# Scaling of the DeltaNet tiles: one VectorE operation each for values and keys, decay of the state on GpSimd

## The edit

The values' scaling by beta (`vb`) and the transposed keys' scaling (`kt`) move from ScalarE, four operations of one head each, to VectorE, one 128x512 operation each with the factor broadcast. In the 14 tiles before the own ones, beta is folded into the exponent (`gln` = log beta + gcum), so `N` is one multiplication. `r` no longer adds `vb`; TensorE adds it by four more products per tile in `vnew`. The state's decay moves to GpSimd (`kept`), and VectorE adds the new part in one operation. The rest of the diff, left out here, is semaphore counts and the tiles' allocation.

```diff
+                    raw_beta = sm[:, :, R_B:R_B + H]
+                    gs.do(nc.vector.scalar_tensor_tensor(out=gln[:, :, :], in0=raw_beta, scalar=-1.0, in1=raw_beta, op0=ALU.mult, op1=ALU.min))
...
+                    gs.do(nc.vector.scalar_tensor_tensor(out=gln[:, :, :], in0=sm[:, :, R_B:R_B + H], scalar=0.0, in1=gln[:, :, :],
+                                                        op0=ALU.min, op1=ALU.subtract))
...
+                    gs.do(nc.vector.tensor_tensor(gln[:, :, :], gln[:, :, :], gcum[:, :, :], ALU.add))
...
+                    ga.do(nc.scalar.activation(beta[:, :, :], gln[:, :, :], ACT.Exp))
...
-                    "dve": ("kn N LT", "kn qn N at LT"),
-                    "act": ("sq ln rn vb D", "sq ln rnq rn EG vb D attT"),
+                    "dve": ("kn vb N LT", "kn qn vb N at LT"),
+                    "act": ("sq ln rn D", "sq ln rnq rn EG D attT"),
                     "pool": ("X", "X Dq qd")},
-            MID: {"pe": ("E F Z1 E2 F2 Z2 E4 kT Z3",) * 2, "dve": ("Z1 Z2 Z3",) * 2, "act": ("E F E2 F2 E4 kt",) * 2, "pool": ("", "")},
+            MID: {"pe": ("E F Z1 E2 F2 Z2 E4 kT Z3",) * 2, "dve": ("Z1 Z2 kt Z3",) * 2, "act": ("E F E2 F2 E4",) * 2, "pool": ("", "")},
...
+            def decay(t):
+
+                if t:
+                    waits(pool, t - 1, TAIL)[1]("S")
+                else:
+                    pool.wait_ge(const_set, 7)
+                nc.gpsimd.tensor_tensor(B("kept"), B("state"), col(egl, t), ALU.mult).then_inc(decayed, 1)
...
+                if s == "a3" and t + 1 < NT:
+                    decay(t + 1)
...
-                    step(heads("vnew", T("Z", t), B("r")))
+                    f_dv("vb")
+                    step(heads("vnew", T("Z", t), T("vb", t), (T("Z", t), B("r"))))
...
-                def scale_heads(name, to, by):
-
-                    pe(name)
-                    for h in range(H):
-                        last = nc.scalar.activation(to[:, h, :], bank(name)[:, h, :], ACT.Copy, scale=by[:, h:h + 1])
-                    step(last)
...
-                if s == "f2":
-                    scale_heads("vT", T("vb", t), beta[:, t, :])
...
-                        last = nc.scalar.activation(T("X", t)[:, h, :], T("X", t)[:, h, :], ACT.Exp, scale=-1.0, bias=gcum[:, t, h:h + 1])
+                        last = nc.scalar.activation(T("X", t)[:, h, :], T("X", t)[:, h, :], ACT.Exp, scale=-1.0,
+                                                    bias=(gcum if is_own(t) else gln)[:, t, h:h + 1])
...
-                    scale_heads("kT", T("kt", t), etail[:, t, :])
...
+                    pe("vT")
+                    step(nc.vector.tensor_tensor(T("vb", t), bank("vT"), col(beta, t), ALU.mult))
...
-                    for h in range(H):
+                    for h in range(H if is_own(t) else 0):
                         last = nc.vector.scalar_tensor_tensor(out=T("N", t)[:, h, :], in0=bank("kk")[:, h, :], scalar=beta[:, t, h:h + 1],
                                                               in1=T("X", t)[:, h, :], op0=ALU.mult, op1=ALU.mult)
+                    if not is_own(t):
+                        last = nc.vector.tensor_tensor(T("N", t), bank("kk"), T("X", t), ALU.mult)
...
+                if s == "m3":
+                    pe("kT")
+                    step(nc.vector.tensor_tensor(T("kt", t), bank("kT"), col(etail, t), ALU.mult))
...
-                    f_ac("vb")
-
-                    for h in range(H):
-                        last = nc.vector.scalar_tensor_tensor(out=single["r"][:, h, :], in0=bank("kS")[:, h, :], scalar=nbeg[:, t, h:h + 1],
-                                                              in1=T("vb", t)[:, h, :], op0=ALU.mult, op1=ALU.add)
-                    step(last)
+                    step(nc.vector.tensor_tensor(B("r"), bank("kS"), col(nbeg, t), ALU.mult))
...
                     pe("state")
-                    for h in range(H):
-                        last = nc.vector.scalar_tensor_tensor(out=single["state"][:, h, :], in0=single["state"][:, h, :],
-                                                              scalar=egl[:, t, h:h + 1], in1=bank("state")[:, h, :],
-                                                              op0=ALU.mult, op1=ALU.add)
-                    step(last)
+                    dve.wait_ge(decayed, t + 1)
+                    step(nc.vector.tensor_tensor(B("state"), B("kept"), bank("state"), ALU.add))
```

More of the change, by code:

```diff
@@ L214, in projection_and_scores @@
         ident, triu, score = [early[n] for n in "ident triu score".split()]
-        gcum, beta, nbeg, etail, egl = [early[n] for n in "gcum beta nbeg etail egl".split()]
+        gcum, beta, nbeg, etail, egl, gln = [early[n] for n in "gcum beta nbeg etail egl gln".split()]
         zeros = score[:, 1, 0:B_HEADS * P]
@@ L353, in side @@
                     else:
-                        sp.wait_ge(gate_act, 7)
+                        sp.wait_ge(gate_act, 9)
                         sp.dma_start(blocks[3].rearrange("t (h p) -> (t h) p", p=P), gates_T[:, :]).then_inc(gates_out, 16)
@@ L496, in gates @@
                                                         op0=ALU.mult, op1=ALU.min))
+                    raw_beta = sm[:, :, R_B:R_B + H]
+                    gs.do(nc.vector.scalar_tensor_tensor(out=gln[:, :, :], in0=raw_beta, scalar=-1.0, in1=raw_beta, op0=ALU.mult, op1=ALU.min))
                 elif k == 1:
-                    dve.wait_ge(gate_act, 4)
+                    dve.wait_ge(gate_act, 5)
                     gs.do(nc.vector.scalar_tensor_tensor(out=sp_a[:, :, :], in0=sp_a[:, :, :], scalar=0.0, in1=sp_b[:, :, :],
@@ L502, in gates @@
                                                         in1=alog[:, :].unsqueeze(1).to_broadcast([P, NT, H]), op0=ALU.mult, op1=ALU.mult))
-                    gs.do(nc.vector.tensor_scalar(beta[:, :, :], beta[:, :, :], 1.0, None, ALU.add))
-                    gs.do(nc.vector.reciprocal(beta[:, :, :], beta[:, :, :]))
+                    gs.do(nc.vector.scalar_tensor_tensor(out=gln[:, :, :], in0=sm[:, :, R_B:R_B + H], scalar=0.0, in1=gln[:, :, :],
+                                                        op0=ALU.min, op1=ALU.subtract))
                 elif k == 2:
-                    dve.wait_ge(gate_act, 6)
+                    dve.wait_ge(gate_act, 8)
                     gs.do(nc.vector.tensor_tensor(etail[:, :, :], glast[:, :, :], gcum[:, :, :], ALU.subtract))
+                    gs.do(nc.vector.tensor_tensor(gln[:, :, :], gln[:, :, :], gcum[:, :, :], ALU.add))
                 else:
-                    dve.wait_ge(gate_act, 8)
+                    dve.wait_ge(gate_act, 10)
                     gs.do(nc.vector.scalar_tensor_tensor(out=nbeg[:, :, :], in0=beta[:, :, :], scalar=-1.0, in1=egc[:, :, :],
@@ L666, in gates @@
                     ga.do(nc.scalar.activation(alog[:, :], alog[:, :], ACT.Exp))
-                    ga.do(nc.scalar.activation(beta[:, :, :], sm[:, :, R_B:R_B + H], ACT.Exp, scale=-1.0))
-                    act.wait_ge(gate_dve, 2)
+                    act.wait_ge(gate_dve, 3)
+                    ga.do(nc.scalar.activation(gln[:, :, :], gln[:, :, :], ACT.Exp))
                     ga.do(nc.scalar.activation(sp_b[:, :, :], sp_b[:, :, :], ACT.Exp))
                     ga.do(nc.scalar.activation(sp_b[:, :, :], sp_b[:, :, :], ACT.Ln, bias=one_col[:, :]))
+                    ga.do(nc.scalar.activation(gln[:, :, :], gln[:, :, :], ACT.Ln, bias=one_col[:, :]))
                 elif k == 1:
@@ L811, in side @@
                     elif what == "gates" and n == 0:
-                        pe.wait_ge(gate_dve, 4)
+                        pe.wait_ge(gate_dve, 5)
                         pe.wait_ge(v_low, NB)
@@ L816, in side @@
                     elif what == "gates":
-                        pe.wait_ge(gate_act, 6)
+                        pe.wait_ge(gate_act, 7)
                         nc.tensor.transpose(side_bank[0:NT * H, 2 * NT * H:2 * NT * H + P], flat(gcum), ident[:, :]).then_inc(gate_pe, 1)
@@ L825, in side @@
                             pe.wait_ge(v_low, NB)
-                            pe.wait_ge(gate_act, 7)
+                            pe.wait_ge(gate_act, 9)
                             pe.wait_ge(lowered, len(index.units))
@@ L958, in deltanet_and_selection @@
         gg, ln_qk = sb("gg", [P, 1]), sb("ln_qk", [P, 1])
-        gcum, beta, nbeg, etail, egl = [kept[n] for n in "gcum beta nbeg etail egl".split()]
+        gcum, beta, nbeg, etail, egl, gln = [kept[n] for n in "gcum beta nbeg etail egl gln".split()]
         rot, table = sb("rot", [P, 2, 2, 1024]), sb("table", [P, 2, 2, 1024])
@@ L975, in deltanet_and_selection @@
         sq = rn = sb("sq", [P, 2, H, P])
-        single = {n: sb(n, [P, H, P]) for n in "E F E2 F2 r vnew state".split()}
+        single = {n: sb(n, [P, H, P]) for n in "E F E2 F2 r vnew state kept".split()}
         single |= {n: spare[:, k, :].rearrange("p (h s) -> p h s", h=H) for k, n in enumerate(("osq", "oz"))}
```

(14 more changed lines are left out.)

## The program it belongs to

```python
beta = sigmoid(b); g = -exp(a_log) * softplus(a + dt_bias); gc = cumsum(g)   # within a chunk
decay = exp(gc[c] - gc[s])                       # c >= s
m = strict(k*beta @ k.T * decay); a = m + I
u, w = solve(a, [v*beta, k*beta*exp(gc)])
att = (q @ k.T) * decay; k_tail = k * exp(gc_last - gc)
# scan over the chunks
v_new = u - w @ state
out   = (q*exp(gc)) @ state + att @ v_new
state = state * exp(gc_last) + k_tail.T @ v_new
```

## The kernel as it stood

| what | value |
|---|---|
| median of 3 runs | 1135.67 us (1133.8 to 1142.7) |
| profiled execution, its own time | 1134.93 us |
| profiled execution, span of the slowest core | 1133.1 us (8 cores: 1114.9 to 1133.1) |
| PE busy | 943.9 us (83%) |
| DVE busy | 698.3 us (62%) |
| ACT busy | 649.0 us (57%) |
| POOL busy | 458.0 us (40%) |

### One profiled run, no edit

The page is one execution under the profiler, slowest core; times in us unless marked ns, Lnnn a source line. Parts: engine busy times, 40 slices in busy tenths (PEclk is TensorE's granted clock), DMA queues, the critical chain, the costliest instruction groups (busy, mean ns, idle before and its releaser), DMA issues. The chain is left out here.

```text
span 1133.1 us, 17126 instructions; the slowest of 8 cores (1114.9 to 1133.1 us)
## 1 busy us (share of the span) xinstructions
PE 943.9 (83%) x5917; PEld 817.3 (72%) x5917; DVE 698.3 (62%) x1265; ACT 649.0 (57%) x1202; POOL 458.0 (40%) x645
## 2 busy tenths in 40 slices
PE   4979899999999746577878778665888889999996
PEld 3757678888888625566767667663666789999996
DVE  4667455657554585888886644644888545555543
ACT  5444346767666466688887445223766545455442
POOL 2220437567554346665655564300100033344440
PEclk9889989999999957998999989996999999999999
DMA  6727656563444346865524331205100144555551
GB/s 192 225 90 198 205 169 183 172 212 113 144 145 142 102 91 116 223 162 137 144 72 108 94 85 32 53 1 204 39 1 2 60 145 163 174 177 178 199 191 38
DMA packets 121445, 146.71 MB, mean 129 GB/s; under 512 B 32560, under 2 KB 86416, under 8 KB 120592
## 3 DMA queue, kind: packets, MB, share of 16 engines
q1 hardware_dynamic: 115024, 135.66, 42.0%
q10 hardware_dynamic: 6336, 9.96, 2.5%
HBM read 123.02 MB, written 22.58 MB: 128 GB/s over the span
## 5 line engine op out<-in xcount | busy, mean ns | idle before, releaser
L288 POOL TENSOR_TENSOR wl<-e_front,wh 128x1024 fp32r<-128x1024 f32 x53 | 129.7, 2448 | 204.8 <-ACT wh L605 204.6
L769 PE MATMUL ps<-xh,wh 128*128 128x512 f32 (+1 forms) x480 | 180.7, 377 | 18.8 <-DVE xl L303 13.2
L1635 POOL TENSOR_TENSOR m_wl<-m_raw,m_wh 128x1024 fp32r<-128x1024 f32 x38 | 91.9, 2418 | 247.7 <-ACT m_wh L1792 247.7
L771 PE MATMUL ps<-xh,wl 128*128 128x512 f32 (+1 forms) x480 | 176.7, 368 | 0.0
L770 PE MATMUL ps<-xl,wh 128*128 128x512 f32 (+1 forms) x480 | 176.7, 368 | 0.0
L769 PEld LDWEIGHTS ps<-xh,wh 128*128 128x128 f32 x480 | 92.9, 194 | 40.4 <-issue 16.6
L479 DVE SCALAR_TENSOR_TENSOR conv_out<-ps,cw,conv_out 128x511 f32<-128x511 f32 (+3 forms) x108 | 77.5, 718 | 69.7 <-ACT conv_out L625 67.0
L770 PEld LDWEIGHTS ps<-xl,wh 128*128 128x128 f32 x480 | 93.1, 194 | 14.3 <-issue 0.5
L771 PEld LDWEIGHTS ps<-xh,wl 128*128 128x128 f32 x480 | 92.7, 193 | 14.8
L1732 PE MATMUL m_ps<-m_ah,m_wh 128*128 128x256 f32 x320 | 93.9, 293 | 3.9 <-DVE m_al L1971 2.9
L1792 ACT ACTIVATE m_wh<-m_raw 128x1024 fp32r<-128x1024 f32 x72 | 75.6, 1050 | 35.0 <-DMA m_raw<-w_units 35.0
(11 more groups left out here) (256 smaller groups left out, 2406.3 us busy)
## 6 DMA issues: line engine op xcount, KB each, us to landing
m_raw<-w_units SPq DMA_DIRECT2D x72, 512.0 KB, 3.9
e_front<-w_proj SPq DMA_DIRECT2D x54, 512.0 KB, 4.5
x_raw<-xT SPq DMA_DIRECT2D x32, 512.0 KB, 6.9
projT<-conv_out ACTq DMA_DIRECT2D x32, 256.0 KB, 3.9
e_front<-projT SPq DMA_DIRECT2D x32, 256.0 KB, 5.7
e_front<-gates_dram SPq DMA_DIRECT2D x16, 256.0 KB, 5.2
n_dram<-g_N SPq DMA_DIRECT2D x16, 256.0 KB, 2.4
g_Dinv<-dinv_dram SPq DMA_DIRECT2D x16, 256.0 KB, 3.0
```

The source lines that it names most:

```text
L288: engine.tensor_tensor(wl[:, n % WR], w_raw[:, n % RAW], wh[:, n % WR].bitcast(fp32), ALU.subtract).then_inc(done, 1)
L769: nc.tensor.matmul(acc, high[:, k, :], part(xh), start=(k == 0), stop=False)
L771: last = nc.tensor.matmul(acc, low[:, k, :], part(xh), start=False, stop=(k == KC - 1))
L1635: engine.tensor_tensor(wl[:, n % RING, :], raw[:, n % RAW, :], wh[:, n % RING, :].bitcast(fp32), ALU.subtract).then_inc(done, 1)
```

## A guess before measuring

A loop through the engines' queues bounds the bisection rounds, TensorE and the hand-overs the later ones. +4 us in some ten bisection rounds and -1 to +1 us in some eight later make about +3 us: 1138 us, range 1127 to 1150.

## Timing with the edit

The edit cost 1.5% of the run time.

The changed kernel took 1156.52 us (median of 5 runs, 1147.58 to 1162.82) against 1135.67 us before. The ratio to the kernel before is 1.0146, 95% interval 1.0094 to 1.0197, so it is slower by about 1.5%. The profiled execution took 1152.61 us; the spans of its cores go from 1130.0 to 1150.8 us (before 1114.9 to 1133.1). Some executions find the cores of a die at a lower granted clock and take some per cent longer; medians quoted here can include them, ratios and traces do not.

What follows compares the result with a forecast made beforehand.

Steps and rivals of the forecast that it cites:

- the loop through the engines' queues: DeltaNet rounds during the bisection: TensorE waits for VectorE's N and r, VectorE for the state's products; no engine alone sets the round.
- 1.3 us a tile leaves the loop: VectorE in the DeltaNet rounds: state update falls from 1.12 to 0.69 us, r and N by 0.44 us each.
- put the decay at nothing: GpSimd: the state's decay, about 1.26 us a tile, fits into its 77.7 us of waiting.
- `vb` and `kt` only cancel the savings on VectorE: VectorE's queue, bisection rounds: vb and kt bring 1.37 us, cancelling the 1.3 us saved; +0.05 us net a round.
- `kt` falls into idle time later: VectorE in some eight rounds after the bisection: kt costs nothing there, while vb is partly in the way.
- ScalarE's relief is worth 0.4 us a round: ScalarE in the bisection rounds: losing kt (1.1 us a tile) and vb (about as much) counts for 0.4 us a round.
- the products cost 1.26 us a tile, partly hidden: TensorE between r and the state: extra products add 1.26 us a tile; about 0.5 us a round hides behind transfer waits.
- The way to slower that was named: DeltaNet loop: no saving reaches it, all 16 extra product groups do, 20 us, giving 1156 us; slower by over 1%: chance 0.21.
- +4 us: Some ten bisection rounds in all: products +1.26, VectorE +0.05, ScalarE -0.4, hidden about -0.5 us a round.
- -1 to +1 us: Some eight rounds after the bisection in all: 1.26 - 1.32 us a round, with VectorE's vb partly in the way.

## Review

### Why the prediction was wrong

**The outcome and its main cause.** The change lost 16.2 us in the DeltaNet stage (304.0 to 320.2 us, means of the cores, one traced execution each) because it put two costs on the loop through the engines' queues, the scaling on VectorE (9.0 us) and the products on TensorE (6.1 us), and the savings meant to pay for them hardly reached it. The stage is the time from the first update of the state on VectorE to the last, fifteen tiles later, and a round the time from one update to the next. The runs add up in three steps:

| kernel | stage, us | step |
|---|---|---|
| before | 304.0 | |
| only `vb` and `kt` moved to VectorE | 313.0 | +9.0 |
| also `N` and `r` in one operation, the state's update in one with the decay on GpSimd | 314.1 | +1.1 |
| also the products of `vb` on TensorE (the whole change) | 320.2 | +6.1 |

In the other order the costs are of like size: putting `vb` and `kt` back on ScalarE takes 9.8 us from the changed kernel, and moving `vb` back into `r` 6.9 us. The ratios to the kernel before put the whole change last as well (1.0146), but not the other two in the order of the stages: 1.0103 (1.0036 to 1.017) with only the scaling moved, 1.0064 (1.0016 to 1.0113) with all but the products. The intervals overlap, and the two ran on different chips, so the sizes rest on the traces; a step of one or two microseconds is within the spread of the cores.

The granted clock was not the same in these traces: 0.925 over the stage before, 0.918, 0.887 and 0.901 down the table. What it can have cost is estimated from TensorE's busy time in the stage, since the first three kernels of the table give TensorE the same products there: 229.7, 232.4 and 234.5 us. So up to 2.7 of the 9.0 us can be the clock's, and up to 2.1 us of the second step, without which it would be about -1 us. The products' 6.1 us are not, as the clock was higher with them than without. Likewise, between the changed kernel and the one with the scaling back on ScalarE busy time went from 244.0 to 240.3 us, up to 3.7 of the 9.8 us. No run held the clock fixed.

**That the change acts in the DeltaNet rounds, on a loop and not on one full engine:** right. VectorE was busy 34.5 of 40 us before and 35.7 after.

**That 1.3 us a tile leaves the loop, as TensorE waits for `N` and `r` and VectorE's update of the state gets shorter:** this is the step that failed most. Over 16 tiles it was to pay 21 us, and the second step of the table, which holds all three savings and the decay, is +1.1 us, or about -1 us if all that the clock can have cost there is taken off.

For `r`, TensorE waits for something else at the same time. This is a round of the changed kernel, core 3:

```profile
606.17 0.68 DVE L1516 TENSOR_TENSOR g_LT<-g_ps,e_off 128x512 f32<-128x512 f32 x1
...
606.77 0.68 DVE L1533 TENSOR_TENSOR g_r<-g_ps,e_nbeg 128x512 f32<-128x512 f32 x1
...
607.00 1.10 PE L1223 MATMUL g_ps<-g_sq,k_ones 128*128 128x512 f32 x2 [0.32 <-DVE g_LT L1516]
...
607.93 0.38 PE L1212 MATMUL g_ps<-g_vb,g_Z 128*128 128x128 f32 x2
```

and the same place before, core 4:

```profile
615.57 0.68 DVE L1506 TENSOR_TENSOR g_LT<-g_ps,e_off 128x512 f32<-128x512 f32 x1
...
616.17 1.12 DVE L1523 SCALAR_TENSOR_TENSOR g_r<-g_ps,e_nbeg,g_vb 128x128 f32<-128x128 f32 x4
...
616.39 1.10 PE L1207 MATMUL g_ps<-g_sq,k_ones 128*128 128x512 f32 x2 [0.64 <-DVE g_LT L1506]
```

Ahead of the products with `r`, TensorE makes the next tile's sums of squares, 1.10 us, and these start when `LT` is done. Before, `r` ended at 617.29 us and the sums of squares at 617.49. After, `r` ends at 607.45 us and they at 608.10. From the start of `LT` to the first product of `vnew` it took 1.84 us before and 1.81 us after (rounds 5 to 8, all cores). The wait that the profile put down to `r` was tied with another. In 13 of the 16 tiles the sums of squares stand there and ended with `r` or later (before, in 100 of 104 cases over the cores). In the last three none stand there, and the products start 0.05 to 0.06 us after `r` ends in both kernels (medians of the cores), so up to 1.3 us of the saving (3 times 0.44) could count there.

For the state's update, the decay that made it possible went to GpSimd, and there it stands ahead of GpSimd's work on `X` and on the rotary table. Those then met VectorE's trial updates (changed kernel, core 3):

```profile
534.32 1.03 POOL L1171 TENSOR_TENSOR g_kept<-g_state,e_egl 128x512 f32<-128x512 f32 x1
535.32 1.25 POOL L1144 TENSOR_TENSOR g_X<-e_front,e_upper_far 128x512 f32<-128x512 f32 x1
...
536.13 2.76 DVE L1440 SCALAR_TENSOR_TENSOR g_trial<-g_drop,g_trial 128x1 int32<-128x1 int32 x1
536.54 2.33 POOL L1199 TENSOR_TENSOR g_rot<-g_rot,g_table 128x1024 f32<-128x1024 f32 x1
538.92 0.69 DVE L1523 TENSOR_TENSOR g_Z<-g_Z,g_ps 128x512 f32<-128x512 f32 x1
```

An operation whose median is 160 ns took 2.76 us and ended with GpSimd's, at 538.9 us; `Z` and `N` stood behind it. All 31 trial updates took 9.3 us a core before, 15.9 after, and 10.7 with the decay back on VectorE, where the stage was 1.4 us shorter in spite of the longer update. The Trainium skill, page "SBUF — State Buffer", section "Who interferes with whom", says that a VectorE instruction with two SBUF inputs contends with a GpSimd instruction that reads SBUF, and that issue order decides who blocks. The trace agrees on the contention: the trial update reads two tiles of SBUF, and all 52 that took over 0.4 us on the eight cores of the changed kernel ended within 0.1 us of a GpSimd operation. It agrees only in part on the order: before, all 37 such updates ended with an operation that had begun ahead of them, but after, 28 of the 52 ended with one that had begun behind them, as here (the update at 536.13 us, the rotation at 536.54). Where GpSimd's operations follow each other without a gap, the update was held over the next one too, and the decay lengthens such a row by 1.03 us.

The prediction put the decay at nothing because it fits into GpSimd's waits for transfers; it did fit, but it moved what stands behind it.

For `N`, TensorE's waits did not fall: 35.0 us a core after, 29.3 before (means of the cores, 440 to 800 us). With `vb` and `kt` back on ScalarE they were 24.9 us, with the decay back on VectorE 29.6, and with only the scaling moved 35.3. This fits a gain of the shorter `N` that `vb` and the held trial updates, ahead of it in the queue, take back. `N` was not taken apart in a run of its own, so what it is worth alone is not shown.

**That `vb` and `kt` only cancel the savings on VectorE, and that `kt` falls into idle time later:** wrong. With everything else as before they cost 9.0 us. `vb` stood ahead of `Z` and `N`, and `kt` ahead of `Z`, `LT` and `r`, all of which TensorE waits for. With the same work placed behind `N` and behind `r` the cost was 5.1 us, so the position is worth up to 3.9 of the 9.0 us. Not all of the 3.9 need be the queue's: TensorE's busy time, for the same products, was 232.4 and 229.5 us in the two, so up to 2.9 us of it can be the clock's (0.918 and 0.930), which differed together with the position. In the late rounds VectorE is not idle at that point, because the selection's last long operations end just ahead of it (1.51 us at 716.13 in the run with only the scaling moved, and `kt` directly behind; so it was in five of the last six tiles on that core). By rounds, 5.9 of the 9.0 us were lost in the last five of the fifteen, where the prediction had `kt` cost nothing. The other 5.1 us are not the clock's (TensorE was busy 229.7 us before and 229.5 with the scaling later), and what makes them up was not isolated; the late variant still has `vb` ahead of `N` in the two own tiles, `kt` can still hold VectorE's next operation, and TensorE's first step of the next inverse waits for `kt` in place of the last `Z`.

**That ScalarE's relief is worth 0.4 us a round:** not shown. ScalarE's busy time fell clearly (32.5 to 26.5 of 40 us), but the kernel that had nothing but this relief and VectorE's two operations was slower, so the relief was worth less than they cost. No run took it apart. The Trainium skill, page "Perfetto Trace Analysis", section "Optimizing Scalar/DVE Operations", says that offloading some work from VectorE to ScalarE may make sense if VectorE is saturated. This change went the other way, with VectorE the fuller of the two (34.5 against 32.5 of 40 us), and moving the scaling back to ScalarE shortened the stage by 9.8 us, which agrees with the advice.

**That the products cost 1.26 us a tile, partly hidden:** the size was about right and the hiding was larger than thought. `vnew` became 1.0 us a tile longer, 16.3 us over the 16 tiles, and leaving the products out gave back 6.1 us of stage. So about 10 us were hidden, where the prediction hid 5. Beside what they were hidden was not taken apart.

**The sum and the range:** 1138 us with a range to 1150 us was too low, since costs of 15 us met savings of about none. The sum's parts, +4 us and -1 to +1 us, also make nearer +4 than the +3 it took, which is of no weight. The way to slower that was named, 20 us of products with no saving reaching the loop, was right that hardly any saving reached it and wrong on the cost: the products were worth 6.1 us of stage and the scaling, which it left out, 9.0. That its 1156 us stands beside the measured 1156.52 is luck.

### What to carry to other kernels

An operation moved to another engine costs more than its time there: list what stands behind it in that engine's queue and who waits for that, and put it behind the operations that TensorE waits for (here worth up to 3.9 of 9.0 us). Before counting a saving on a wait, look at what else ends within the same few tenths of a microsecond; here sums of squares on TensorE tied with `r`, and a saving of 0.44 us a tile showed no gain. Before sizing a step from one trace, compare the granted clock and TensorE's busy time of the two. Idle time on GpSimd is not free either, if the work put there moves its later operations onto VectorE's.

### What the runs showed of the hardware

A VectorE operation on 128x1 elements with both inputs in SBUF, 0.16 us by its median, took up to 1.83 us before and up to 4.54 us after, and ended together with a GpSimd operation beside it. Over the bisection such holds came to 4 us a core before (9.3 us less 31 times 0.16) and to 11 us after.

In the last tile, TensorE's products fell to the lower of their two levels in the middle of `vnew`. Here is the changed kernel on core 3; each line is two instructions:

```profile
772.85 0.39 PE L1214 MATMUL g_ps<-g_r,g_Z 128*128 128x128 f32 x2
...
773.80 0.63 PE L1212 MATMUL g_ps<-g_vb,g_Z 128*128 128x128 f32 x2
```

The granted clock of this core fell from full to half (2.4 to 1.2 GHz) at 773.2 us. In these two stretches it is the third value from the end:

```profile
772.00:773.30 1.30, 1.22 (x10) 1.23 (x11) 0.02 (x1) 0.00 (x0) 0.00 (x0) 0.96 0.00 0
773.40:779.00 5.60, 4.91 (x23) 4.62 (x22) 0.00 (x0) 0.60 (x1) 0.00 (x0) 0.50 0.00 0
```

TensorE had stood idle for 1.86 us ahead of `vnew`, and the products of `out` that follow stayed at 0.63 us a pair. The last round took 20.7 us, 2.9 us more than before, the largest difference of any round. Part of that is the clock. Before, this round took 16.8 us on the three cores whose granted clock stayed full, 18.1 us on the four where its mean was 0.91, and 19.4 us on the one where it was 0.79. After, it fell on all eight cores: 20.3 us at a mean of 0.83 on four, and 21.1 to 21.2 us at 0.77 on the others.
